# One head's key strips multiplied without a split and kept on chip, V loaded in one piece, and a ring of eight slots

### Which function is being tuned?

```python
xn = rmsnorm(x, g_mix)
z = xn @ w_in + b_in
zq, zk, zv, zi, zf, zo, zu, zc, zb, zga, zgb = jnp.split(z, _split_points(), axis=-1)
k = heads(zk, M_DK) * (M_DK ** -0.5)
...
s = jnp.einsum('bhtd,bhsd->bhts', q, k) * jnp.exp(logw - m_t[..., None])
...
C_new = decay[..., None, None] * C + jnp.einsum('bhs,bhsd,bhse->bhde', wk, k, v)
n_new = decay[..., None] * n + jnp.einsum('bhs,bhsd->bhd', wk, k)
...
merged = jax.nn.sigmoid(zga) * (h_a @ p_a) + jax.nn.sigmoid(zgb) * (y_b @ p_b)
x = x + merged @ w_o
u = jax.nn.relu(rmsnorm(x, g_ffn) @ w_up)
x = x + (u * u) @ w_down
```

### What does the change do?

The columns of q, k, v and o (and the rows of p_a, the biases and the states) are put in another order for each core on the host, so that the core's own head comes first; these strips come from a tensor of the core's own. The two k strips of that head (four steps) go to a tile outside the ring and stay there. They are not split: TensorE multiplies 128 by 128 blocks of them, as they are, by q of 40 tokens, straight into the layout that a fold gives. From END of wo1 on, the kept strips are turned in 16 pairs of transposes, ScalarE copies each pair out, and GpSimd copies the matching block of V beside it, for the same K and V products as before. V comes as one chunk of 1,024 KB. The four chunks of K and V weights are gone, and the ring has eight slots.

```diff
+NATIVE = [n in ("k00", "k01") for n in NAMES]
...
-NKV = 4
-KVK = KD // NKV
-KV_EVERY = 24
-KV_STEPS = [START[ID["up0"]] + KV_EVERY * (k // KVK) + 3 * (k % KVK) for k in range(KD)]
-KV_AT = KV_STEPS[::KVK]
-KV_END = KV_STEPS[-1]
+FOLD_AT = [END[ID["wo1"]] + 12] + [END[ID[f"up{s}"]] + 3 for s in range(6)]
+K_TURN = [FOLD_AT[0] + 1 + 4 * k for k in range(3)] + [FOLD_AT[1] + 3]
+K_TURN += [FOLD_AT[w] + 3 + 4 * k for w in range(2, 6) for k in range(3)]
+KV_AT = [t + 4 for t in K_TURN]
+KV_END = KV_AT[-1]
+V_AFTER = START[ID["wo0"]] + 4
...
-RING = 10
+RING = 8
...
+        wk = tile("w_k_own", [P, 2, DB, SW])
...
+                wv = tile("w_v_own", [P, KD, DH], stack=early)
+                kvw = tile("kv_weights", [P, 2, KVW], stack=early)
...
+        def native_view(i):
+            return SLOT[0][:, RANK[i] % 2, 0:SB * NQ].rearrange("p (k t) -> p k t", k=SB)
+
+        k_turned = FOLD[1][:, 0:DK]
...
+            for kind, n in ISSUE:
+                if kind == "chunk":
+                    load(n)
+                elif kind == "k":
+                    sp.dma_start(wk[:, n].rearrange("p c n -> p (c n)"), weights_of(START[ID[f"k0{n}"]], DB)) \
+                      .then_inc(k_landed[n], 16)
                 else:
-                    sp.dma_start(to[:, 0:KVK * KVW], kv_w[g0]).then_inc(landed[n % RING], 16)
...
+                    sp.wait_ge(s_yp, YB)
+                    sp.dma_start(wv[:], v_own.rearrange("p (k n) -> p k n", k=KD)).then_inc(s_wv, 16)
...
+                for k in range(KD):
+                    if (END[ID[f"up{s - 1}"]] if s else 0) < K_TURN[k] <= END[ID[f"up{s}"]]:
+                        pool.wait_ge(s_wv, 16)
+                        if k >= 2:
+                            pool.wait_ge(s_kvu, k - 1)
+                        g.tensor_copy(kvw[:, k % 2, DK:], wv[:, k]).then_inc(s_vc, 1)
...
-            def r_cols(i):
+            def own_r_cols(i):
 
                 h, s = int(NAMES[i][1]), int(NAMES[i][2])
                 k = slice(SB * s, SB * (s + 1))
+                act.wait_ge(step_used, END[i] + 1)
+                act.wait_ge(s_r, 2)
+                a.activation(rT_p[:, k, h], native_view(i)[:, :, 0:OWN], ACT.Copy, scale=SCALE)
+                a.activation(rT_s[:, k, h], native_view(i)[:, :, OWN:], ACT.Copy, scale=SCALE).then_inc(s_rT, 1)
+
+            def own_k_copy(k):
+
+                act.wait_ge(s_kt, k + 1)
+                if k >= 2:
+                    act.wait_ge(s_kvu, k - 1)
+                a.activation(kvw[:, k % 2, 0:DK], k_turned, ACT.Copy).then_inc(s_kc, 1)
...
+                if NATIVE[i]:
+
+                    if k == 0:
+                        pe.wait_ge(k_landed[RANK[i]], 16)
+                        pe.wait_ge(s_q, 1)
+                    for b in range(SB):
+                        ins = product(native_view(i)[:, b], wk[:, RANK[i], k, P * b:P * (b + 1)],
+                                      qT[:, DB * int(name[1]) + k, HALO:], k == 0 and b == 0, k == last)
+                    ins.then_inc(step_used, 1)
+                    return
...
+                turned = sum(t < END[i] + 3 for t in K_TURN)
+                if turned and FBANK[i] == 1 and i <= ID["up7"]:
+                    pe.wait_ge(s_kc, turned)
...
+            def turn_own_k(k):
+
+                if k == 0:
+                    pe.wait_ge(s_ms2, 1)
+                pe.wait_ge(posted, RANK[max(i for i in range(NS) if END[i] + 3 < K_TURN[k])] + 1)
+                if k > 0:
+                    pe.wait_ge(s_kc, k)
+                c = P * (k % SB)
+                for d in range(DB):
+                    ins = pe.transpose(k_turned[:, P * d:P * (d + 1)], wk[:, k // SB, d, c:c + P], ident)
+                ins.then_inc(s_kt, 1)
 
             def keys_values(k):
 
-                c, kk = divmod(k, KVK)
                 if k == 0:
                     pe.wait_ge(s_yg, YB)
-                    pe.wait_ge(posted, ID["wo0"] + 1)
-                w = unsplit_chunk(c)[:, KVW * kk:KVW * (kk + 1)]
+                    pe.wait_ge(posted, RANK[ID["wo0"]] + 1)
+                pe.wait_ge(s_kc, k + 1)
+                pe.wait_ge(s_vc, k + 1)
+                w = kvw[:, k % 2]
                 for n, (k0, nk) in enumerate(KEYS):
                     ins = product((M[0], M[1], FOLD[0])[n][0:nk, 0:KVW], xaT[:, k, k0:k0 + nk], w, k == 0, False)
-                if kk == KVK - 1:
-                    ins.then_inc(native_used, 1)
+                ins.then_inc(s_kvu, 1)
```

More of the change, by code:

```diff
@@ L109 @@
 PLACE = [(i - ID["o"]) % 2 if i >= ID["o"] else int(n in ("u", "c", "b")) for i, n in enumerate(NAMES)]
-FBANK = [(i - ID["wo0"]) % 2 if i <= ID["wo1"] else 1 if i <= ID["up5"] else (i - ID["up6"]) % 2 for i in range(NS)]
+NATIVE = [n in ("k00", "k01") for n in NAMES]
+RANK = [sum(NATIVE[:i]) if NATIVE[i] else i - sum(NATIVE[:i]) for i in range(NS)]
+NFOLD = NS - sum(NATIVE)
+FBANK = [(RANK[i] - RANK[ID["wo0"]]) % 2 if i <= ID["wo1"] else 1 if i <= ID["up5"] else (i - ID["up6"]) % 2
+         for i in range(NS)]
+SPLIT = [g for g, (i, _) in enumerate(STEPS) if not NATIVE[i]]
+SPLIT_RANK = {g: n for n, g in enumerate(SPLIT)}
+OF_HEADS = [n in ("q", "v", "o") or n[0] == "k" or n[0:2] == "pa" for n in NAMES]
 def before(place):
-    return [max((j for j in range(i) if place[j] == place[i]), default=None) for i in range(NS)]
+    return [max((j for j in range(i) if place[j] == place[i] and not NATIVE[j]), default=None) for i in range(NS)]
 PLACE_BEFORE, FBANK_BEFORE = before(PLACE), before(FBANK)
@@ L141, with row_of @@
 R2 = END[ID["wo1"]] + 10
-LEAD = 2
 OWN_AT = START[ID["v"]]
 def chunks():
-    out, g, kv = [], 0, 0
+    out, issue, g = [], [], 0
     while g < NSTEP:
-        while kv < NKV and KV_AT[kv] + LEAD < g + CHUNK:
-            out.append(("kv", kv, 0))
-            kv += 1
+        if NATIVE[STEPS[g][0]]:
+            issue.append(("k", RANK[STEPS[g][0]]))
+            g += DB
+            continue
+        if g == V_AFTER:
+            issue.append(("v", 0))
         end = OWN_AT if g < OWN_AT else OWN_AT + DB if g == OWN_AT else NSTEP
         n = min(CHUNK, end - g)
+        issue.append(("chunk", len(out)))
         out.append(("own" if g == OWN_AT else "w", g, n))
         g += n
[L158 to L163, removed]
+    return out, issue
+CHUNKS, ISSUE = chunks()
+CHUNK_OF = {g: (n, g - g0) for n, (_, g0, size) in enumerate(CHUNKS) for g in range(g0, g0 + size)}
 SINGLE = [g for g in range(NSTEP - 6, NSTEP) if CHUNK_OF[g][1] > 0]
-RING = 10
+def row_of(g):
+    own = OF_HEADS[STEPS[g][0]]
+    c_own = [h for h in range(OWN_AT, OWN_AT + DB)]
+    return own, sum(OF_HEADS[STEPS[h][0]] == own and h not in c_own for h in range(g))
+RING = 8
 WR = 4
@@ L223, in build @@
             q_hl = tile("q_high_low", [P, SB, M2], F32R, stack=gen)
+        with ExitStack() as gen:
+            kvb = tile("kv_bias", [1, KVW], stack=gen)
         Dp = tile("key_weights", [P, TP])
@@ L260, in build @@
                 cst = tile("C_state", [P, DB, NB, DH + 1], stack=early)
-                vblk = tile("v_by_sequence", [KEYS[2][1], NG, DH + 1], stack=early)
+                with ExitStack() as until:
+                    vblk = tile("v_by_sequence", [KEYS[2][1], NG, DH + 1], stack=until)
+                wv = tile("w_v_own", [P, KD, DH], stack=early)
+                kvw = tile("kv_weights", [P, 2, KVW], stack=early)
                 ktok = tile("k_tok", [P, 3, DK], stack=early)
                 vtok = tile("v_tok", [P, 3, DH + 1], stack=early)
-                kvb = tile("kv_bias", [1, KVW], stack=early)
             tile("under_x_tok", [P, 3 * D], stack=gen)
@@ L307, in build @@
         s_set, s_gwz, s_pz = sem("memsets_done"), sem("gate_w_zeroed"), sem("probs_zeroed")
+        k_landed, s_wv = [sem(f"own_k_landed{s}") for s in range(2)], sem("own_v_landed")
+        s_rT, s_kt, s_kc = sem("own_r_T_ready"), sem("own_k_turned"), sem("own_k_copied")
+        s_vc, s_kvu = sem("own_v_copied"), sem("kv_weights_used")
         s_xown, s_con, s_vec, s_small, s_con2 = (sem(n) for n in ("x_own_in", "consts_in", "vecs_in", "small_in",
@@ L369, in _, with weights_of @@
         def _(sp):
+            def weights_of(g, size):
+                own, row = row_of(g)
+                return (w_own if own else w_stream)[row * P:(row + size) * P, :].rearrange("(p c) n -> p (c n)", p=P)
             def load(n):
@@ L372, in load @@
                 if n >= RING:
[L374 to L378, removed]
+                    _, o, used = CHUNKS[n - RING]
+                    sp.wait_ge(step_used, o + used)
                 to = raw[:, n % RING].rearrange("p c n -> p (c n)")
                 if kind == "w":
-                    row = g0 - (DB if g0 > OWN_AT else 0)
-                    src = w_stream[row * P:(row + size) * P, :].rearrange("(p c) n -> p (c n)", p=P)
+                    src = weights_of(g0, size)
                     first = [g for g in range(g0, g0 + size + 1) if g == g0 + size or g in SINGLE][0] - g0
@@ L386, in load @@
```

(153 more changed lines are left out.)

27 lines of the change are left out of this document (12 added, 15 removed).

### Where does the old version spend its time?

The page is one execution under the profiler, slowest core; times in us unless marked ns, Lnnn a source line. Parts: engine busy times, 40 slices in busy tenths (PEclk is TensorE's granted clock), DMA queues, the critical chain, the costliest instruction groups (busy, mean ns, idle before and its releaser), DMA issues.

```text
span 821.0 us, 12136 instructions; the slowest of 8 cores (814.4 to 821.0 us)
## 1 busy us (share of the span) xinstructions
PE 707.8 (86%) x3178; PEld 437.9 (53%) x3178; DVE 659.1 (80%) x683; ACT 565.1 (69%) x630; POOL 74.9 (9%) x81
## 2 busy tenths in 40 slices
PE   3678999998998999799998999898978777787886
PEld 1344766644655788465564645555634323353675
DVE  2659797888787999989987777768977777787776
ACT  4578686776686688568866667558767666675664
POOL 1001004000000132300010201131011000000000
PEclk9979699998899999899999999999999999999999
DMA  8999999999999999999999999999999999999993
GB/s 265 301 350 342 346 340 322 346 341 348 326 336 340 307 335 345 338 341 330 343 362 326 343 342 343 331 341 341 340 338 336 343 341 340 331 340 340 343 308 144
DMA packets 38791, 271.31 MB, mean 330 GB/s; under 512 B 4523, under 2 KB 5179, under 8 KB 6608
## 3 DMA queue, kind: packets, MB, share of 16 engines
q1 hardware_dynamic: 38034, 268.90, 96.8%
q0 software_dynamic: 224, 1.14, 0.4%
q10 hardware_dynamic: 472, 0.51, 0.3%
HBM read 268.98 MB, written 1.55 MB: 330 GB/s over the span
## 4 chain that ended last, share of the span: by engine, by line
PE 43%; DMA 36%; DVE 8%; ACT 6%; issue 4%; POOL 1%; SPq 1%; DVEq 0%; ACTq 0%; POOLq 0%
PE ps L1241 42%; DMA raw<-in_w_stream 34%; DVE w_low L841 6%; ACT w_high L587 5%; DMA raw<-in_kv_w 2%; POOL v_by_sequence L536 1%; PE ps L1353 1%; SPq L384 1%; ACT x_all_T L621 0%; POOL merged L513 0%; DVE z_c L1060 0%; SPq L398 0%; ACT L690 0%; DVE x_sq_sums L1110 0%; PE ps L1431 0%
## 5 line engine op out<-in xcount | busy, mean ns | idle before, releaser
L841 DVE TENSOR_TENSOR w_low<-raw,w_high 128x1024 fp32r<-128x1024 f32 x499 | 602.1, 1246 | 138.4 <-ACT w_high L587 133.9
L587 ACT ACTIVATE w_high<-raw 128x1024 fp32r<-128x1024 f32 x497 | 501.8, 1050 | 198.0 <-PE ps L1241 99.7
L1241 PE MATMUL ps<-w_high,x_own_high_low 128*84 128x512 f32 x544 | 193.0, 438 | 22.9 <-ACT w_high L587 21.5
L1241 PE MATMUL ps<-w_low,x_own_high_low 128*84 128x512 f32 x544 | 183.6, 420 | 19.6 <-DVE w_low L841 18.8
L1241 PEld LDWEIGHTS ps<-w_low,x_own_high_low 128*84 128x84 f32 x544 | 81.6, 161 | 87.9 <-issue 59.3
L1241 PEld LDWEIGHTS ps<-w_high,x_own_high_low 128*84 128x84 f32 x544 | 80.5, 161 | 77.1 <-issue 53.2
L1241 PE MATMUL ps<-w_low,u_high_low 128*84 128x512 f32 (+1 forms) x320 | 86.7, 368 | 33.7 <-DVE w_low L841 33.3
L1241 PE MATMUL ps<-w_high,u_high_low 128*84 128x512 f32 (+1 forms) x320 | 85.9, 366 | 5.1 <-ACT w_high L587 4.3
L1241 PEld LDWEIGHTS ps<-w_low,u_high_low 128*84 128x84 f32 x320 | 41.9, 154 | 74.5 <-issue 72.7
L1241 PEld LDWEIGHTS ps<-consts,strip_rows 84*128 84x128 f32 (+1 forms) x544 | 70.9, 204 | 4.9 <-issue 1.2
L1241 PE MATMUL ps<-consts,strip_rows 84*128 84x42 f32 (+1 forms) x544 | 68.9, 290 | 0.3 <-ACT strip_rows L604 0.3
(11 more groups left out here) (259 smaller groups left out, 437.9 us busy)
## 6 DMA issues: line engine op xcount, KB each, us to landing
raw<-in_w_stream SPq DMA_DIRECT2D x245, 1024.0 KB, 20.8
raw<-in_kv_w SPq DMA_DIRECT2D x4, 768.0 KB, 16.8
raw<-in_w_stream SPq DMA_DIRECT2D x6, 512.0 KB, 23.2
x_tok<-in_x_all SPq DMA_DIRECT2D x2, 1024.0 KB, 25.2
C_state<-in_c_state POOLq DMA_DIRECT2D x1, 1032.0 KB, 13.9
c_sample_out<-C_state SPq DMA_DIRECT2D x1, 1032.0 KB, 18.7
raw<-in_c_own SPq DMA_DIRECT2D x1, 1024.0 KB, 7.4
x_tok<-in_x_all SPq DMA_DIRECT2D x1, 640.0 KB, 33.7
```

The costliest lines, as they stand in the source:

```text
L587: a.activation(wh[:, g % WR], raw[:, n % RING, j], ACT.Copy).then_inc(high_done, 1)
L841: v.tensor_tensor(wl[:, n % RING, j, c], raw[:, n % RING, j, c], wh[:, g % WR, c].bitcast(F32), ALU.subtract).then_inc(low_done, 1)
L1241: return nc.tensor.matmul(out, lhsT, rhs, start=start, stop=stop, skip_group_check=True)
```

### How fast was the old version?

| | |
|---|---|
| time, median of two runs | 823.99 us |
| the profiled execution | 823.78 us |
| its span, slowest of eight cores | 821.0 us (814.4 to 821.0) |
| busy: TensorE, VectorE, ScalarE, GpSimd | 707.8, 659.1, 565.1, 74.9 us |
| moved by DMA | 271.31 MB, 330 GB/s over the span |
| chain that ended last | TensorE 43%, DMA 36%, VectorE 8%, ScalarE 6% |

### Did it help?

The kernel now needs 0.76% less time.

The changed kernel takes 816.47 us, the median of 11 runs; the kernel before took 822.52 us beside it (10 runs). The ratio is 0.9924, with a 95% interval of 0.991 to 0.9937: the change saves about 6.2 us (5.2 to 7.4 by the interval), clear of the noise and within 2%.

The account below looks back on a forecast made before the run. The prediction took weight transfers to bound the kernel nearly end to end. From 824 us it took 6.2 us for bytes and added 1.5 us for the smaller ring: about 819 us, range 811 to 827 us.

Parts of the forecast that it names:

- the bytes: On the weight-transfer path: four 768 KB K and V chunks go, one 1,024 KB V chunk comes; 2.1 MB less, 6.2 us.
- the term of the ring: Eight ring slots in place of ten: a TensorE stall drains the queue sooner, above all before 290 us; costs 1 to 2 us.
- five chunks in flight: With two slots fewer, about five of seven chunks stay in flight; still a full queue in steady work.
- The place that the forecast named: The stretch before 290 us, where a TensorE stall was above all expected to drain the shorter queue.
- way to the other side: Five chunks don't cover the stalls; rate falls from 340 to about 328 GB/s, costing 29 us, near 847 us; slower by over 2%: 0.05.
- TensorE's extra work: Half of TensorE's added time falls where K is turned, beside a lighter transfer, and should mostly hide there.
- raw products and turns: On TensorE: 32 small raw products and 32 turns, each 0.127 to 0.29 us, together 8 to 19 us.
- Its sum, TensorE 0 to 11 us busier: Over the kernel, added raw products and turns against sixteen matmuls (5.7 us) and two folds removed: TensorE 0 to 11 us busier.
- The count of records: On TensorE: two folds counted as sixteen products; cost of one product taken as 68.9 us / 544.

### Why was the prediction right in its sum and wrong in a term?

The forecast was 819 us, 811 to 827, no change by more than 2%; the kernel took 816.47 us against 822.52 us, a ratio of 0.9924 (0.991 to 0.9937). The forecast set out from 824 us, the median of two runs, took off 6.2 us for the bytes and added 1.5 us for a smaller ring. Of the 2.5 us that it is off, 1.5 us lie in that starting point (822.52 us over ten runs) and most of the rest in the term of the ring.

The main cause is the bytes. The weights of one head's K were read twice before, once in the k strips and once more as two thirds of four chunks of 768 KB; the change reads them once, and the profile's bytes read from HBM fall from 268.98 to 266.89 MB. The kernel is bound by its transfers (on the profiled core of both traces the DMA share is 0.99 or 1.00 from 60 to 740 us), so 2.1 MB at some 340 GB/s are worth 6.2 us. The forecast had this term, at this size. Two runs show it from both sides: the kernel before with only these bytes left out took 816.54 us against 822.76 us, and the changed kernel with 2.1 MB of idle loads put back took 822.6 us, as before.

The step that failed is the price of the ring. The forecast took 1 to 2 us for eight slots in place of ten, for stalls of TensorE that would drain the shorter queue, above all before 290 us. It was mis-sized. With the bytes put back the changed kernel ran at 0.9996 (0.9986 to 1.0006) of before, so eight slots and all the rest of the change together cost nothing, to within 0.8 us, and no stretch of the trace from 60 to 740 us shows them, with a DMA share of 0.99 or 1.00. The forecast counted on five chunks in flight; a landing time of 19.1 us at 3.1 us a chunk is about six.

What two slots cost depends on what sits in the ring. In the kernel before, the same eight slots alone cost 10.7 us (ratio 1.0133), and not before 290 us, where the DMA share was 1.00 at 339 GB/s, but between 410 and 520 us, where it fell to 0.83 to 0.91. There each K and V chunk was used up over ten steps, and the loads, issued in order, waited behind its slot for up to 17.7 us. With ten slots they waited nearly as long (up to 17.0 us, 45.4 us in three waits against 51.2 us) at a DMA share of 0.99 to 1.00: ten slots had the depth to live through that, eight had not. With eight slots and the four products of a chunk in successive steps, so that its slot comes free six steps sooner, the cost was gone (ratio 1.0005, 0.9986 to 1.0024). The forecast priced the ring by the number of slots and the time to landing, and didn't look at the waits for these slots in the trace (59.2 us in four waits before the change). The change takes these chunks out of the ring in the same move in which it makes the ring smaller.

The place that the forecast named does count once the ring is shorter still. Its way to the other side, a rate that falls for want of chunks in flight, is real but lies one step further on: with six slots the changed kernel lost its gain (ratio 1.0018, 0.9993 to 1.0043), at 315 to 326 GB/s between 165 and 355 us, where it has 339 and 337 with eight.

The forecast also said that TensorE's extra work would mostly hide. It does: without 28 of the 32 transposes and 14 of the 16 copies the changed kernel took 817.12 us, which is no faster. The forecast put raw products and turns at 8 to 19 us, and the trace has 7.5 and 6.2 us. Its sum, TensorE 0 to 11 us busier, doesn't show: the folds went from 68.9 to 60.8 us and the products of the k strips from 21.8 to 15.4 us, so that by these rows as much work went as came. TensorE's busy time as a whole, 694.9 us against 707.8, can't tell, as it moves with the granted clock (a mean of 0.959 against 0.948 on these cores): the changed kernel with the bytes put back has 713.1 us at 0.932. The count of records was loose too: the forecast took the eight products of a fold as eight records, where the trace lists each twice, so the two folds that went are 32 records, and the 32 raw products are 64. None of this changes the time, since TensorE isn't the bound: the kernel before with fewer bytes has TensorE busy for 706.8 us, the changed kernel for 694.9 us, and both take 816.5 us.

What stays open: how much the eight slots, the four steps without a split and the raw products are worth by themselves in the changed kernel. Only their sum with the turns was measured, and it is nil within the interval of 0.9986 to 1.0006; a cost of the ring that the missing splits pay back is not ruled out by a run.

### What carries over to other kernels?

Where the DMA share is 1.00 from end to end, count bytes: a weight that is read twice is worth its second reading at the measured rate, even if the engines must do extra work to avoid it, as long as they keep pace. Price a ring by its number of slots and its longest-held slot together: loads issued in order stop behind one slot that is used up slowly, and the chunks already in flight must last until it is free. The profile shows the hold as a wait of the DMA queue on that slot's line, and whether it costs anything in the DMA share beside it: here 45.4 us of such waits cost nothing with ten slots, and 51.2 us went with a loss of 10.7 us with eight. Data that is used up slowly is better kept outside the ring, or used up in one go; then the ring can be smaller.

### What did the runs show of the hardware that was not expected?

The time from issue to landing of a 1 MB chunk is mostly time in the queue. Over the whole kernel its median was 20.8 us with ten slots (the kernel before), and 19.1 us with eight and 12.6 us with six (the changed kernel). From 620 to 740 us, with a DMA share of 1.00, the medians were 26.6, 20.2 and 14.0 us, and the rate was the same with all three, 340 or 341 GB/s. At about 3.1 us for a megabyte, the 14.0 us of six slots are an estimated four to five chunks in flight (14.0 / 3.1), and in that stretch these were enough for the full rate. What more slots bought was cover for stalls, at the price of a longer queue.
